# A recurrence in chunks: a head's inverse on the other head's partitions, crossing products among staying ones, masks by GpSimd

## Chip, cores, metric

One core of a Trainium2 chip (of 8 that it has). The time is the device time of one launch of the whole kernel in microseconds; less is better. Median of three runs of the kernel before: 2914.16 us (2910.38 to 2919.11).

## What is computed

Two transformer blocks on 512 tokens of width 1024, in fp32. The first has a mixer with a two-directional recurrence (8 heads of 64) beside a pooling branch, then a product-key expert layer; the second has two feed-forward layers around an attention mixer. The change touches the recurrence alone:

```python
def step(state, inp):                       # 512 steps, each direction
    r_t, w_t, k_t, v_t, kk_t, a_t = inp
    sa = jnp.einsum('bhvk,bhk->bhv', state, -kk_t)
    state = (state * w_t[:, :, None, :] + sa[..., :, None] * (kk_t * a_t)[..., None, :]
             + v_t[..., :, None] * k_t[..., None, :])
    out = jnp.einsum('bhvk,bhk->bhv', state, r_t)
    return state, out
```

## The kernel before

The recurrence (`recurrence`, L1257) runs between the front (projections, decays, keys) and `mixer_out`. It takes the 512 tokens in 8 chunks of 64 and both directions d = 0, 1 side by side. Within a chunk the 64 steps become products of 64x64: the pairwise terms of the chunk, the inverse of a unit triangular matrix, and products with the carried state S. The 8 heads lie in 4 pairs p; of a pair, head h = 0 has partitions 0 to 63 and head h = 1 has 64 to 127. A product therefore uses one quarter of the 128x128 array. It *stays* when its output lies on the partitions of its operands (`own`), and it *crosses* when its output lies on the other head's (`other`).

`tiles` (L1408) is the list of the 8 (pair, head); a named step is 8 products for each direction, 16 in all. Each engine walks through the turns i = -2 to 7 in an order written out by hand: the chunk i is carried through the state (X, D1, X1, Y1, Y2, Y3, S, O), the chunk c = i + 1 is inverted (DD, E, D4, R3, D8, R4, N) and gets its transposes and v (B, K, V, KG), and for n = i + 2 the pairwise terms are made (Lb, L). `PE_STEPS`, `DVE_STEPS` and `ACT_STEPS` (L1290 to L1299) list these steps; from them `counts` makes the semaphore value that each step leaves, on one semaphore for each engine and direction, so that a waiting engine waits for all that stands before that step too.

TensorE (L1395 to L1539) in a turn: C0 and C1, the squares of the near part (`product(C[...], L, near)` and back, step DD); X, `ar` by S; V, the transposes of v, in the first four chunks alone (they cross; by symmetry they serve both directions); E, 128 columns wide, with the transposes of `bk[..., 0]`; D4 with the crossing transposes of `bk[..., 1]`; D1 (S by `ar`, no name of its own); X1; R3 with KG (L of the other head by v, a crossing product, L1473); Y1; D8; R4 of the inverse (L1498); Lb (L1504); Y2 and Y3 between them; N (L1516); L, the wide products of `bk` and `ar` into `head_banks` (L1525), staying and crossing alternately; S and O (128 rows deep, L1535 and L1538). The carried chain of chunk i and the inversion of chunk i + 1 alternate step by step.

VectorE adds and masks out of PSUM: `near` (L1625), `far` (L1635), `L` (L1639, 128x512, strictly past terms), `PP` (L1660, 128x512, terms up to the token itself), the sums of the inverse into RB, pair and RF (L1604, L1609, L1621), the copy of E's second half into RB (L1605), X, Y and S. ScalarE copies results out of PSUM: pair (L1553), v (L1557), near (L1560), TB (L1562), X1 (L1567), KG (L1573), pair again (L1576), NT (L1579). GpSimd adds the identity (`add_identity`, L1382: four operations of 64x256 a chunk), places v into YV (L1358) and splits tiles for the next stage into high and low parts (`split_pool` L1363 and L1365, `split_unit`). The queue of SP loads those tiles: two of the four `pool_again` loads wait for an earlier split (L1342), and the four `w_out_w` loads come behind them (L1345). It also starts the spreading of the bias table (L1338), 2.6 MB.

PSUM has 8 banks: four for each direction. `four(i)` (L1324) gives A = bank 1, D = bank 3, and Q and C change places between banks 0 and 2 from turn to turn.

Of the kernel before, what the change touches and what calls it, by code (L numbers as in the profile page):

```python
# [59 lines left out]
for _name, _n in VECTORS:  # L60
# [6 lines left out]
          ("heads_up0", 128), ("heads_up1", 128), ("low_incl", 64), ("up_incl", 64), ("eye", 64),  # L67
# [1189 lines left out]
def recurrence(nc, ar, bk, v, w_end, consts, o, line, lines, first):  # L1257
# [4 lines left out]
    with ExitStack() as ctx:  # L1262
        signal = Signals(nc, ctx)

        def sb(name, *shape):
# [4 lines left out]
        L, PP = sb("L", 2, PAIRS), [sb(f"PP{n}", 2, PAIRS) for n in range(3)]  # L1270
# [3 lines left out]
        YV = [sb(f"YV{n}", PAIRS, 2) for n in range(2)]  # L1274
# [6 lines left out]
        identity_added = [signal(f"rec_identity_added{d}") for d in range(2)]  # L1281
        spread = signal("bias_spread")
# [11 lines left out]
        DVE_STEPS = (("X", 0, AFTER_FIRST), ("E", 1, EVERY), ("R3", 1, EVERY), ("Y1", 0, EVERY), ("Y2", 0, EVERY), ("R4", 1, EVERY),  # L1294
                     ("near", 2, EVERY), ("Y3", 0, EVERY), ("far", 2, EVERY), ("L", 2, EVERY), ("St", 0, range(1, LAST)), ("S", 0, BUT_LAST),
                     ("O", 0, EVERY),
                     ("PP", 2, EVERY))
        ACT_STEPS = (("DD", 1, EVERY), ("V", 1, range(TURNED)), ("D4", 1, EVERY), ("TB", 1, EVERY), ("X1", 0, EVERY), ("KG", 1, EVERY),
                     ("D8", 1, EVERY), ("N", 1, EVERY))  # L1299
# [27 lines left out]
        def head_banks(i, d, plane):  # L1327

            return banks[:, d, 1 - i % 2:3 - i % 2, :, plane]
# [19 lines left out]
        def _(gp):  # L1349
            def place_v(c):  # L1350
                for d in both:
                    turned_by, chunk = (d, c) if c < TURNED else (1 - d, LAST - c)
                    gp.wait_ge(by_act[turned_by], ACT_AT["V", chunk])
                    if c >= 2:
                        gp.wait_ge(pe_done[d], PE_AT["O", c - 2])
                    for h in both:
                        rows = halves[1 - h]
                        nc.gpsimd.tensor_copy(YV[c % 2][rows, d, :, h], v[rows, :, at(c, d)]).then_inc(v_placed[d], 1)  # L1358
                        gp.wait_ge(v_placed[d], 2 * c + h + 1)
# [16 lines left out]
            def add_identity(c):  # L1376
                for d in both:
                    gp.wait_ge(by_dve[d], DVE_AT["L", c])
                    if c > 0:
                        gp.wait_ge(by_dve[d], DVE_AT["R4", c - 1])  # L1380
                    for h, own in enumerate(halves):
                        nc.gpsimd.tensor_tensor(pair[own, d, :, 1], L[own, d, h], bcast(consts("eye")[own], 1, PAIRS), ALU.add  # L1382
                                                ).then_inc(identity_added[d], 1)

            add_identity(0)
            for c in EVERY:
                if c < LAST:
                    add_identity(c + 1)
                place_v(c)
                if c < PAIRS:  # L1390
                    split_pool(c)
                else:
                    split_unit(c - PAIRS)

        @block.tensor  # L1395
        def _(pe):
# [14 lines left out]
            for i in TURNS:  # L1411
                c, n = i + 1, i + 2
                A, D, Q, C = four(i)
                if inside(c):
                    for d in both:
                        vector("far", c, d)
                        vector("L", c, d)
                        vector("St" if i > 1 else "S", i - 1, d)
                        for p, h, own, _ in tiles:
                            product(C[own, d, p, 0], L[own, d, h, p], near[own, d, p])  # L1420
                        for p, h, own, _ in tiles:
                            mm = product(C[own, d, p, 1], near[own, d, p], L[own, d, h, p])
                        mm.then_inc(pe_done[d], 1)
                if inside(i) and i > 0:
                    for d in both:
                        vector("S", i - 1, d)
                        vector("O", i - 1, d)
                        for p, h, own, _ in tiles:
                            mm = product(D[own, d, p, 0], ar[own, d, 0, p, at(i, d)], S[i % 2][own, d, p])
                        mm.then_inc(pe_done[d], 1)  # L1430
                if inside(c):
                    if c < TURNED:
                        for d in both:
                            vector("PP", c, d)
                            for p, h, own, other in tiles:
                                mm = product(Q[other, d, p, 0], v[own, p, at(c, d)], eye[own])
                            mm.then_inc(pe_done[d], 1)
                    for d in both:
                        pe.wait_ge(identity_added[d], 2 * c + 2)
                        vector("PP", c, d)  # L1440
                        scalar("DD", c, d)
                        scalar("V", c, d)
                        for p, h, own, _ in tiles:
                            mm = product(A[own, d, p], pair[own, d, p, 0], pair[own, d, p, 1:3])
                            side = product(Q[own, d, p, h], bk[own, d, 0, p, at(c, d)], eye[own])
                        mm.then_inc(pe_done[d], 1)
                        side.then_inc(pe_done[d], 1)
                    for d in both:
                        pe.wait_ge(pe_done[d], PE_AT["B", c])
                        for p, h, own, other in tiles:  # L1450
                            mm = product(C[own, d, p, 0], pair[own, d, p, 2], pair[own, d, p, 0])
                            side = product(Q[other, d, p, h], bk[own, d, 1, p, at(c, d)], eye[own])
                        mm.then_inc(pe_done[d], 1)
                        side.then_inc(pe_done[d], 1)
                if inside(i):
                    if i > 0:
                        for d in both:
                            vector("X", i, d)
                            for p, h, own, _ in tiles:
                                product(D[own, d, p, 1], S[i % 2][own, d, p], ar[own, d, 1, p, at(i, d)])  # L1460
                    for d in both:
                        scalar("KG", i, d)
                        scalar("N", i, d)
                        for p, h, own, _ in tiles:
                            mm = product(D[own, d, p, 0], RF[own, d, p], (X if i else KG)[own, d, p])
                        mm.then_inc(pe_done[d], 1)
                if inside(c):
                    for d in both:
                        vector("E", c, d)
                        scalar("TB", c, d)  # L1470
# [2093 lines left out]
```

## Time and profile before

| | |
|---|---|
| median of three runs | 2914.16 us (2910.38 to 2919.11) |
| profiled execution, span | 2913.8 us |
| mean granted TensorE clock | 0.974 |
| the recurrence, by the profile | 174 to 356 us |
| busy over the whole span | TensorE matmuls 2644.0, weight loads 1801.7, VectorE 1881.3, ScalarE 1248.5, GpSimd 762.7 us |
| instruction packets over the span | 119, 1.95 MB |

In the profile PE is TensorE's matmuls, PEld its weight loads, DVE is VectorE, ACT ScalarE and POOL GpSimd. All matmuls of the recurrence have one line, that of the helper `product` (L1406), so they are told apart by their operands: `rec_banks<-near,RB` is written from near and RB. "issue" as the releaser of an idle time means that the engine waited for nothing that the profile shows. A product of fp32 leaves two matmul records and two weight-load records.

### The profile page before, as it was taken

How to read it: one execution, taken by the hardware profiler on the slowest of the kernel's cores; microseconds unless marked ns; L12 is line 12 of the kernel's file. 1: busy time of each engine (PE TensorE's matmuls, PEld its weight loads, DVE VectorE, ACT ScalarE, POOL GpSimd, SP SyncE). 2: the span in 40 equal slices, each digit the busy share in tenths (PEclk: the TensorE clock that was granted, in tenths of full speed). 3: DMA queues.
4: the chain of work that ended last, by engine and by line, in shares of the span. 5: the costliest groups of instructions: out<-in, count | busy, mean ns of one | idle time of the engine just before them, and what ended most of it. 6: DMA issues, size and time to landing. Idle time of an engine off the chain costs nothing. (4 is left out here: it accounts for less than half of the span.)

```text
span 2913.8 us, 44027 instructions
## 1 busy us (share of the span) xinstructions
PE 2644.0 (91%) x16052; PEld 1801.7 (62%) x16052; DVE 1881.3 (65%) x3780; ACT 1248.5 (43%) x2748; POOL 762.7 (26%) x684
## 2 busy tenths in 40 slices
PE   8979999998787888889899899999999999999998
PEld 6669865453333333445555555699866777788876
DVE  7966668768967757976666665576666734555522
ACT  5622244444434343555556553444435455322221
POOL 0223214444444545444444444100000000000000
PEclk9989999999999989999999999999999999999999
DMA  4220128999999999999999999756421211323231
GB/s 159 69 71 22 40 95 314 394 340 422 416 379 420 422 405 422 417 410 419 420 419 418 419 420 420 271 188 181 151 71 56 66 58 62 102 94 94 85 134 49
DMA packets 128591, 714.85 MB, mean 245 GB/s; under 512 B 14232, under 2 KB 17176, under 8 KB 61720
## 3 DMA queue, kind: packets, MB, share of 16 engines
q0 software_dynamic: 73728, 536.90, 45.0%
q1 hardware_dynamic: 53528, 173.37, 17.6%
q8 instruction: 119, 1.95, 0.3%
q10 hardware_dynamic: 1152, 2.10, 0.2%
q14 instruction: 64, 0.52, 0.1%
HBM read 707.07 MB, written 7.86 MB: 245 GB/s over the span
## 5 line engine op out<-in xcount | busy, mean ns | idle before, releaser
L2245 PE MATMUL expert_total<-uv_rows,h 128*128 128x512 f32 x960 | 459.8, 614 | 71.6 <-ACT h L2411 71.0
L2159 POOL DMA_INDIRECT uv_rows<-in_peer_uv,expert_ids x288 | 340.6, 1183 | 418.2 <-PE expert_total L2245 248.3
L2672 DVE CUSTOM_DVE_ANT_0 uv_rows<-uv_rows,h_tok 128x1024 f32<-128x1024 f32 x240 | 291.6, 1224 | 162.7 <-DMA uv_rows<-in_peer_uv,expert_ids 160.0
L2245 PEld LDWEIGHTS expert_total<-uv_rows,h 128*128 128x128 f32 x960 | 174.6, 194 | 315.8 <-ACT h L2411 159.8
L2407 ACT ACTIVATE expert_acts<-expert_dots 128x1 f32<-128x1 f32 x384 | 77.6, 202 | 495.3 <-DVE expert_dots L2672 494.7
L2222 PE MATMUL expert_total<-uv_rows,h 128*128 128x512 f32 x384 | 190.4, 644 | 41.2 <-ACT h L2401 41.2
L2691 DVE TENSOR_TENSOR ffn_half_w_lo<-uv_rows,ffn_half_w_hi 128x1024 fp32r<-128x1024 f32 (+1 forms) x136 | 162.0, 1192 | 81.8 <-ACT ffn_half_w_hi L2431 78.6
L2431 ACT CAST ffn_half_w_hi<-uv_rows 128x1024 fp32r<-128x1024 f32 (+1 forms) x136 | 137.8, 1014 | 113.6 <-PE score_out L2276 63.3
L2222 PEld LDWEIGHTS expert_total<-uv_rows,h 128*128 128x128 f32 x384 | 76.8, 207 | 151.9 <-issue 123.6
L2274 PE MATMUL score_out<-ffn_half_x_hi,ffn_half_w_hi 128*128 128x256 f32 x528 | 167.7, 318 | 0.0
L2664 DVE CUSTOM_DVE_ANT_0 uv_rows<-uv_rows,h_tok 128x1024 f32<-128x1024 f32 x96 | 116.4, 1226 | 73.6 <-DMA uv_rows<-in_peer_uv,expert_ids 73.0
L2411 ACT ACTIVATE h<-const_sb,expert_weights 128x128 f32<-128x128 f32 x384 | 154.3, 402 | 12.5
L2275 PE MATMUL score_out<-ffn_half_x_lo,ffn_half_w_hi 128*128 128x256 f32 x528 | 149.7, 283 | 0.0
L2276 PE MATMUL score_out<-ffn_half_x_hi,ffn_half_w_lo 128*128 128x256 f32 x528 | 149.6, 283 | 0.0
L300 PE MATMUL ffn_in_out<-ffn_h_hi,ffn_in_w_hi 128*128 128x512 f32 x350 | 136.8, 391 | 0.0
L302 PE MATMUL ffn_in_out<-ffn_h_hi,ffn_in_w_lo 128*128 128x512 f32 x350 | 136.4, 390 | 0.0
L301 PE MATMUL ffn_in_out<-ffn_h_lo,ffn_in_w_hi 128*128 128x512 f32 x350 | 136.4, 390 | 0.0
L3009 PE MATMUL mix_out<-h_hi,mix_w_hi 128*128 128x512 f32 x303 | 127.6, 421 | 0.7 <-DVE mix_w_lo L3281 0.7
L2245 PE MATMUL expert_total<-h 128*128 128x512 f32 x212 | 106.3, 625 | 22.7 <-ACT h L2411 22.5
L3011 PE MATMUL mix_out<-h_hi,mix_w_lo 128*128 128x512 f32 x303 | 119.3, 394 | 0.0
L3010 PE MATMUL mix_out<-h_lo,mix_w_hi 128*128 128x512 f32 x303 | 118.8, 392 | 0.0
L2245 PE MATMUL expert_total<-uv_spare,h 128*128 128x512 f32 x216 | 103.9, 603 | 16.4 <-ACT h L2411 16.4
(581 smaller groups left out, 6493.8 us busy)
## 6 DMA issues: line engine op xcount, KB each, us to landing
uv_rows<-in_ffn_w_in SPq DMA_DIRECT2D x88, 512.0 KB, 6.0
ffn_in_w<-in_ffn_w_in SPq DMA_DIRECT2D x43, 512.0 KB, 3.5
mix_w<-in_w_in SPq DMA_DIRECT2D x39, 512.0 KB, 3.5
uv_rows<-in_ffn_w_out SPq DMA_DIRECT2D x32, 512.0 KB, 4.1
last_w<-in_ffn_w_out SPq DMA_DIRECT2D x7, 1408.0 KB, 6.2
w_in<-in_w_in SPq DMA_DIRECT2D x19, 512.0 KB, 3.5
wq_w<-in_peer_wq SPq DMA_DIRECT2D x15, 512.0 KB, 4.8
uv_rows<-in_ffn_w_out SPq DMA_DIRECT2D x16, 384.0 KB, 3.5
```

What stands on the lines that cost most here:

```text
L300: nc.tensor.matmul(out[:, b], high, hi[:, k], start=(k == 0), stop=False)
L301: nc.tensor.matmul(out[:, b], high, lo[:, k], start=False, stop=False)
L2159: nc.gpsimd.indirect_dma_start(out=uv[first + j].rearrange("p a d -> p (a d)"), out_offset=None, in_=uv_tab, in_offset=bass.IndirectOffset ...
L2222: mm = nc.tensor.matmul(total[:, t % 2, half], diag[:, b], v[b][:, half * T:(half + 1) * T], start=False, stop=False)
L2245: mm = nc.tensor.matmul(total[:, t % 2, half], diag[:, b], rows_of(t, at)[:, 1, half * T:(half + 1) * T], start=False, stop=False)
L2274: nc.tensor.matmul(ffn_bank(n), high, x_high, start=(k == 0), stop=False)
L2275: nc.tensor.matmul(ffn_bank(n), high, x_low, start=False, stop=False)
L2276: mm = nc.tensor.matmul(ffn_bank(n), low, x_high, start=False, stop=(k == blocks - 1))
L2411: nc.scalar.activation(diag[:, b], consts("ident"), ACT.Copy, scale=scale_[:, col]).then_inc(diagonals, 1)
L2431: nc.scalar.copy(f_hi[:, j % PARTS, 0:count], f_raw[place][:, 0:count]).then_inc(f_rounded, 1)
L2672: a.tensor_tensor_reduce(out=rows, in0=rows, in1=h_tok[:, t], scale=1.0, scalar=0.0, op0=ALU.mult, op1=ALU.add, accum_out=dot[:, b:b + 1]) ...
L2691: a.tensor_tensor(f_lo[:, j % PARTS, some], f_raw[PLACE[j]][:, some], f_hi[:, j % PARTS, some].bitcast(F32), ALU.subtract).then_inc(f_part ...
```

## The change

**L becomes three tiles.** The wide tile L, which VectorE masked in one operation, is no longer made. For the inverse a staying mask is needed and for KG a plain past. `LB` is the near part in the transposed order, from a step of its own (`bk` by `ar`, crossing, so that **a head's inverse lies on the other head's partitions**; `near`, the former Lb, crosses too). ScalarE copies the wide products raw into `LP`, and **GpSimd masks them there**, both planes in one operation of 128x1024 for each direction; plane 0 serves KG, plane 1 serves O in the place of PP.

**Crossing steps among staying ones.** V goes among C1; X and the transposes of `bk[..., 1]` among E; X1 among D4; near among D8; LB among R4; N among Y3. KG now stays (LP of the other head by v of the other head) and stands alone behind R3. D1 comes behind X1, and ScalarE's copy X1 waits for D1.

**Others.** The second half of E goes into RB by ScalarE. `add_identity` is one operation of 128x256 for each direction. YV has one buffer, so `place_v` waits for O of the chunk before; in GpSimd's order the additions and masks of chunk c stand before the placing and the splits of chunk c - 1.

```diff
-        PE_STEPS = (("DD", 1, EVERY), ("X", 0, AFTER_FIRST), ("V", 1, range(TURNED)), ("E", 1, EVERY), ("B", 1, EVERY), ("D4", 1, EVERY),
-                    ("K", 1, EVERY), ("X1", 0, EVERY), ("R3", 1, EVERY), ("KG", 1, EVERY), ("Y1", 0, EVERY), ("D8", 1, EVERY),
-                    ("Y2", 0, EVERY), ("R4", 1, EVERY), ("Lb", 2, EVERY), ("Y3", 0, EVERY), ("N", 1, EVERY), ("L", 2, EVERY),
-                    ("S", 0, BUT_LAST), ("O", 0, EVERY))
+        PE_STEPS = (("DD", 1, EVERY), ("V", 1, range(TURNED)), ("E", 1, EVERY), ("X", 0, AFTER_FIRST), ("K", 1, EVERY), ("B", 1, EVERY),
+                    ("D4", 1, EVERY), ("X1", 0, EVERY), ("D1", 0, AFTER_FIRST), ("R3", 1, EVERY), ("KG", 1, EVERY), ("Y1", 0, EVERY),
+                    ("D8", 1, EVERY), ("near", 2, EVERY), ("Y2", 0, EVERY), ("R4", 1, EVERY), ("LB", 2, EVERY), ("Y3", 0, EVERY),
+                    ("N", 1, EVERY), ("LP", 2, EVERY), ("S", 0, BUT_LAST), ("O", 0, EVERY))
...
+            def mask_past(c):
+                for d in both:
+                    gp.wait_ge(by_act[d], ACT_AT["LP", c])
+                    past = LP[c % 3][:, d].rearrange("p h a b n -> p (h a) (b n)")
+                    nc.gpsimd.tensor_tensor(past, past, bcast(consts(f"past{d}"), 1, 2 * PAIRS), ALU.mult).then_inc(masked[d], 1)
...
+                for d in both:
+                    if inside(c):
+                        pe.wait_ge(identity_added[d], c + 1)
+                        scalar("LP", c, d)
+                        scalar("DD", c, d)
+                        scalar("V", c, d)
+                    if inside(i) and i > 0:
+                        vector("S", i - 1, d)
+                        vector("O", i - 1, d)
+                    for p, h, own, other in tiles:
+                        if inside(c):
+                            mm = product(A[own, d, p], pair[own, d, p, 0], pair[own, d, p, 1:3])
+                        if inside(i) and i > 0:
+                            met = product(D[other, d, p, 0], ar[own, d, 0, p, at(i, d)], S[i % 2][own, d, p])
+                        if inside(c):
+                            side = product(Q[other, d, p, h], bk[own, d, 1, p, at(c, d)], eye[own])
...
-                        for p, h, own, _ in tiles:
-                            mm = product(C[own, d, p, 1], far[own, d, p], RF[own, d, p])
-                        mm.then_inc(pe_done[d], 1)
+                for d in both:
+                    if inside(i):
+                        vector("Y2", i, d)
+                    if inside(c):
+                        vector("R4", c, d)
+                    for p, h, own, other in tiles:
+                        if inside(i):
+                            mm = product(D[own, d, p, 0], NT[own, d, p], X[own, d, p])
+                        if inside(c):
+                            side = product(C[other, d, p, 1], far[own, d, p], RF[own, d, p])
...
+                if inside(n):
+                    for d in both:
+                        ready("LP", n, d)
+                        for h in both:
+                            ins = copy(LP[n % 3][:, d, h], head_bank(i, d, h))
+                        ins.then_inc(by_act[d], 1)
```

## Rows read from the trace of the kernel before

**Rows 1.** Busy time by stretch, 174 to 356 us: the line of sums.
```profile
sum 182.00, PE 169.30 PEld 163.61 DVE 109.40 ACT 50.29 POOL 51.18; mean PE 18.81 PEld 18.18 DVE 12.16 ACT 5.59 POOL 5.69
```
**Rows 2.** Waits, 172 to 356 us: who waited for whom, us, times, longest.
```profile
POOL near_pair L1382 <- DVE L L1639: 117.1, 8, 18.0
...
PE rec_banks L1406 <- issue: 8.1, 6, 3.5
```
**Rows 3.** Timeline, TensorE: the wide step L in three turns (start, us).
```profile
240.13 1.98 PE L1406 MATMUL rec_banks<-ar,bk 64*64 64x128 f32 x64
...
261.40 0.34 PE L1406 MATMUL rec_banks<-ar,bk 64*64 64x128 f32 x4
...
323.13 1.98 PE L1406 MATMUL rec_banks<-ar,bk 64*64 64x128 f32 x64
```
**Rows 4.** Busy time by stretch: R4, a staying step; D4 with crossing ones.
```profile
257.46:258.39 0.93, 0.93 (x39) 0.93 (x37) 0.85 (x3) 0.00 (x0) 0.00 (x0) 1.00 0.07 18
...
270.85:271.78 0.93, 0.93 (x70) 0.93 (x67) 0.72 (x2) 0.21 (x1) 0.00 (x0) 1.00 0.00 0
```
**Rows 5.** Timeline, TensorE and ScalarE: step N and the copy behind it.
```profile
260.20 0.22 PE L1406 MATMUL rec_banks<-RF,far 64*64 64x64 f32 x1
...
260.97 0.84 ACT L1579 COPY NT<-rec_banks 128x256 f32<-128x256 f32 x2 [3.83 <-PE rec_banks L1406]
```
**Rows 6.** Busy time between stops; instruction queue, 256.41 to 338.13 us (packets, MB).
```profile
256.41:274.63 18.22, 18.22 (x632) 17.76 (x632) 12.71 (x29) 5.11 (x12) 6.44 (x10) 1.00 0.02 4
274.63:296.78 22.15, 21.62 (x761) 21.11 (x760) 15.58 (x36) 6.54 (x16) 6.45 (x10) 1.00 0.02 4
...
q8 instruction: 22, 0.36, 1.8%
```
**Rows 7.** Busy time by stretch around two stops; last columns clock, DMA share, GB/s.
```profile
294.26:295.28 1.02, 1.02 (x65) 1.02 (x55) 0.76 (x2) 0.93 (x3) 0.00 (x0) 1.00 0.06 16
295.28:296.78 1.50, 0.97 (x33) 0.83 (x29) 0.94 (x3) 0.08 (x1) 0.00 (x0) 1.00 0.00 0
296.78:297.89 1.11, 1.11 (x38) 1.11 (x39) 0.00 (x0) 0.65 (x2) 0.00 (x0) 1.00 0.00 0
297.89:299.23 1.34, 1.34 (x54) 1.34 (x51) 1.07 (x3) 0.09 (x1) 0.00 (x0) 1.00 0.06 12
...
273.38:274.63 1.25, 1.25 (x71) 1.16 (x65) 0.26 (x1) 1.20 (x3) 0.00 (x0) 1.00 0.00 0
```
**Rows 8.** Groups by line and shape, 172 to 356 us: busy us, mean ns, idle before.
```profile
L1639 DVE TENSOR_TENSOR L<-rec_banks,const_sb 128x512 f32<-128x512 f32 x16 | 11.1, 692 | 3.5 <-PE rec_banks L1406 3.5
...
L1553 ACT COPY near_pair<-rec_banks 128x512 f32<-128x512 f32 x16 | 9.4, 586 | 53.0 <-PE rec_banks L1406 53.0
...
L1625 DVE TENSOR_TENSOR near<-rec_banks,const_sb 128x256 f32<-128x256 f32 x16 | 6.8, 425 | 4.2 <-PE rec_banks L1406 3.6
...
L1573 ACT COPY KG<-rec_banks 128x256 f32<-128x256 f32 x16 | 6.0, 378 | 2.3 <-PE rec_banks L1406 1.8
...
L1382 POOL TENSOR_TENSOR near_pair<-L,const_sb 64x256 f32<-64x256 f32 x32 | 23.9, 746 | 118.9 <-DVE L L1639 117.1
...
L1365 POOL TENSOR_TENSOR pool_lo<-pool_again,pool_hi 128x512 fp32r<-128x512 f32 x4 | 5.1, 1268 | 0.3
```
**Rows 9.** Timeline, TensorE: the first wide step; the first E.
```profile
175.04 3.50 PE L1406 MATMUL rec_banks<-ar,bk 64*64 64x128 f32 x62
...
181.64 0.44 PE L1406 MATMUL rec_banks<-near_pair 64*64 64x128 f32 x4 [0.28 <-ACT v_kept L1557]
```
**Rows 10.** Busy time by stretch and timeline, TensorE: stops beside transfers.
```profile
233.09:238.23 5.14, 5.14 (x127) 5.14 (x129) 2.09 (x5) 0.75 (x2) 0.00 (x0) 0.69 0.02 3
...
227.86:230.74 2.88, 2.88 (x134) 2.82 (x129) 1.33 (x4) 1.95 (x5) 0.00 (x0) 1.00 0.76 263
...
192.43 0.79 PE L1406 MATMUL rec_banks<-near,RB 64*64 64x64 f32 x9 [3.51 <-issue]
...
233.09 1.65 PE L1406 MATMUL rec_banks<-near,RB 64*64 64x64 f32 x25 [2.28 <-issue]
```

More of the change, by code:

```diff
@@ L1421, in _ @@
+                if inside(c):
+                    for d in both:
+                        pe.wait_ge(pe_done[d], PE_AT["K", c])
                         for p, h, own, _ in tiles:
-                            mm = product(C[own, d, p, 1], near[own, d, p], L[own, d, h, p])
+                            mm = product(Q[own, d, p, h], bk[own, d, 0, p, at(c, d)], eye[own])
                         mm.then_inc(pe_done[d], 1)
+                for d in both:
+                    if inside(i):
+                        scalar("KG", i, d)
+                        vector("X", i, d)
+                    for p, h, own, other in tiles:
+                        if inside(c):
+                            mm = product(C[own, d, p, 0], pair[own, d, p, 2], pair[own, d, p, 0])
+                        if inside(i):
+                            side = product(D[other, d, p, 0], RF[own, d, p], (X if i else KG)[own, d, p])
+                    if inside(c):
+                        mm.then_inc(pe_done[d], 1)
+                    if inside(i):
+                        side.then_inc(pe_done[d], 1)
@@ L1424, in _ @@
                 if inside(i) and i > 0:
                     for d in both:
-                        vector("S", i - 1, d)
-                        vector("O", i - 1, d)
+                        pe.wait_ge(pe_done[d], PE_AT["X1", i])
                         for p, h, own, _ in tiles:
-                            mm = product(D[own, d, p, 0], ar[own, d, 0, p, at(i, d)], S[i % 2][own, d, p])
-                        mm.then_inc(pe_done[d], 1)
[L1431 to L1442, printed above, removed]
-                        for p, h, own, _ in tiles:
[L1444 to L1465, printed above, removed]
+                            mm = product(D[own, d, p, 1], S[i % 2][own, d, p], ar[own, d, 1, p, at(i, d)])
@@ L1492, in _ @@
                         mm.then_inc(pe_done[d], 1)
-                if inside(c):
-                    for d in both:
+                for d in both:
+                    if inside(c):
                         scalar("D8", c, d)
                         vector("R3", c, d)
-                        for p, h, own, _ in tiles:
+                    if inside(n):
+                        vector("near", n, d)
+                    for p, h, own, other in tiles:
+                        if inside(c):
                             mm = product(A[own, d, p, 0], pair[own, d, p, 0], pair[own, d, p, 1])
+                        if inside(n):
+                            side = product(Q[other, d, p, 1], bk[own, d, 0, p, at(n, d)], ar[own, d, 0, p, at(n, d)])
+                    if inside(c):
```

182 lines of the change are left out of this document (101 added, 81 removed).

## Prediction

> **What bounds the kernel now.** I first cut the span into stretches. The change touches one stage, the recurrence, from about 174 to 356 us of 2913.8; everything after it needs its output, so what the stage gains or loses passes to the end one for one. Inside the stage TensorE is at work nearly all the time: 169.3 of 182 us against 109 for VectorE, 50 for ScalarE and 51 for GpSimd [rows 1]. The waits say the same from the other side: the long ones belong to GpSimd and ScalarE, which wait for TensorE or for VectorE; TensorE waits for another engine hardly at all, its one long entry is "issue", 8.1 us in 6 pieces [rows 2].
>
> So TensorE's order of work is the clock of the stage. The wide product of a turn starts at 240.13, at 261.40 and, three turns later, at 323.13 [rows 3]: 21.3 us for the turn that still transposes v, then 20.6 a turn.
>
> Next, what a step costs. A step here is one named group of products for both directions, 16 products of 64x64; a product leaves two matmul and two weight-load records. A step that stays on its own halves takes 0.93 us for its 32 matmul records, as in the stretch 257.46 to 258.39 [rows 4]; counts there hold some records of neighbours. Where products that stay and products that cross to the other half are interleaved, 0.93 us hold twice as many, as in D4 with the crossing transposes [rows 4]. That is the rate the change wants to use more. Counted so, a turn before is 21 steps (the 128-wide ones count double), 19.6 us. The missing microsecond is two things: TensorE waits 0.26 us after N for ScalarE's copy (N starts at 260.20, the copy at 260.97, the next step at 261.40 [rows 3, 5]), and it stops now and then for "issue".
>
> That second thing decides this case. Three of its stops end at 256.41, 274.63 and 296.78. Between them the trace counts 632+632 and 761+760 records of matmuls and weight loads, five and six times 253 [rows 6]. From 256.41 to 338.13 the instruction queue moved 22 packets [rows 6], one in 3.7 us, which is the time of 253 records at the plain rate (64 in 0.93). So TensorE's program comes in blocks, one packet each, and a stop stands at a block's edge. How long must a block last? Before the stop that ends at 296.78 the queue moves its packet from 294.26 to 295.28, and work resumes 1.50 us after it; then 1.11 us pass until the next packet starts at 297.89 [rows 7]. Sum: 1.11 + 1.02 + 1.50 = 3.6 us from one edge to the next. At 274.63 the last part is only 1.25 us [rows 7], which makes it 3.4. I take **3.5 us as the floor of a block**, 3.4 to 3.9 as its ends (3.9 with the packet of 1.34 us [rows 7]). A block of plain steps lasts 4 x 0.93 = 3.7 us and hides it; a block of interleaved steps lasts less and cannot.
>
> The Trainium skill, "Runtime: NRT & Kernel Launch", section "Instruction fetch mechanics", says that instructions come in 16 KiB blocks of 256 and that fetching is hidden because the sequencer dispatches slower than blocks arrive. The trace agrees on the block and not on the hiding: work stood still at the edges above. By that rule the change would give what the first rival below gives.
>
> **The change, part by part.** *TensorE, time.* Interleaving takes away X, E's transposes with it, X1, N and V as steps of their own, but KG no longer rides on R3, and LB is one new step, which rides on R4. I count 18 steps in a turn instead of 21: 2.8 us less of pure array time.
>
> *TensorE, program.* LB adds 16 products to every chunk: 352 become 368 products, 1408 become 1472 records, 5.57 become 5.82 blocks a turn.
>
> *TensorE, new waits.* From the hand-off in rows 5 (0.30 us after the last product, plus the copy): E now stands right behind C1, without X between, and waits for the 0.59 us copy [rows 8] of the pair: 0.77 + 0.59 + 0.05 - 0.93 = 0.48 us. While c < 4 it waits for V too, which ScalarE copies (0.37) after both pair copies: 0.77 + 2 x 0.59 + 0.37 + 0.05 - 0.93 = 1.45 us; before, V's wait was 0.28 [rows 9]. N rides on Y3 and so stands right behind R4, whose sum VectorE makes in 0.42 [rows 8]: 0.31 us. N to LP stays 0.26. In front of S and C0 I leave 0.1 in all.
>
> *A steady turn, block by block* (from C0, in us). C0, C1, wait, two thirds of E+X+K: 3.6. The rest, B, D4+X1: 2.5, floor 3.5. D1, R3, KG, Y1: 3.7. D8+near, Y2, half of R4+LB: 2.3, floor 3.5. The other half, wait, Y3+N, wait, half of LP: 2.9, floor 3.5. Three quarters of a block with the rest of LP, S and O: 3.0. Sum **20.8**; without the floor 18.0. The same table for the kernel before (C0, C1, X, part of E: 4.2; rest and D4: 3.3, floor 3.5; X1, R3+KG, Y1: 2.8, floor 3.5; D8 to Lb 3.7; Y3, N, L 4.0; S, O 1.9) also gives **20.8**, against 20.6 measured, since a queue of dispatched work smooths an edge a little. So a steady turn changes by nothing: what interleaving saves on the array is waited for at the edges. Three turns are of this kind: 0.
>
> *Turns with v.* By the same table 22.1 after, less 0.3 for the smoothing, against 21.3 measured: +0.5, three times: +1.5. The two filling turns: LB stands alone in the first, between 0.93 (a step) and 1.75 us (half of the 3.50 that the wide step takes there at the low clock [rows 9]): +1.4; the second gets the V wait without a gain: +0.5. The turn before the last saves two steps and gets the waits: -0.5. The last turn only swaps D1 and X1 in a chain that waits for both: 0. Sum **+2.9 us**.
>
> *Other engines.* VectorE loses L (2 x 0.69), the masks PP (of the same size) and the copy into RB (2 x 0.42, as its other 128x256 operations) and gains LB (2 x 0.43) [rows 8]: about 2.7 us less a turn, not on the path, as TensorE did not wait for it. ScalarE gains four 128x512 copies at 0.59 and two 128x256 at 0.37 [rows 8], 3.1 us, late in the turn when it was idle: 0. GpSimd does two additions instead of four (0.75 each) and two masks of 1024 elements; 256 cost 0.75 and 512 cost 1.27 [rows 8], so 2.3 by that slope to 3.0 by four times the small one, 4.6 to 6.0 a turn. The first reader of a mask is KG of the next turn, over 11 us after LP starts; LP's products, copies and both masks take 2.4 + 6.0 = 8.4: hidden by 3 us. No SP transfer is added or removed in the stage, but the splits that release them stand behind the masks and start 5 to 7 us later.
>
> The profiled execution's span is 2913.8, 0.4 below the median of the runs shown. So 2914.16 + 2.9: **2917**.
>
> **Rivals.** *Delivery is hidden.* If blocks arrive in time after all, steady turns fall to 18.0 and turns with v to 18.9: -2.6 x 3 - 2.4 x 3, the others about +1: 14 us, **2900**. For it: the rate in rows 4. Against: rows 6 and 7, where far fewer interleaved steps already run into the edge. 0.08. It is what the Trainium skill's rule, cited above, would make of it.
>
> *Two more disturbed edges* (slower). While the w_out tiles come in at 263 GB/s, an instruction packet waits: TensorE stands until 233.09 and then needs 5.14 us for a block at a clock of 0.69 [rows 10]; in all 2.3 + 1.4 = 3.7 us. The same happens under the bias transfer, until 192.43 [rows 10]. After, edges are reached sooner and these transfers move against the program. If two more edges fall into them, 2 x 3.7 + 2.9: **2924.5**. One is not enough to pass 0.3%; two are. 0.15.
>
> *The masks are late.* Decides if each takes over 4.5 us; every further us costs 2 us a turn, at 5 some 7 us in all, 2924. Nothing in rows 8 comes near: 0.03. *The interleaving does not overlap* (not what the change says): 24 steps, 2.8 us more in seven turns, 2934. Rows 4 speak against it: 0.02.
>
> **Numbers.** The forecast has 0.72. Measurements of this kernel tell 0.3%, 8.7 us, from no change. The floor's ends move it: at 3.4 and with full smoothing a steady turn is 20.0 and one with v 21, about 4 us less in all; at 3.9 some 1.2 us more in six turns, 7 more. That is 2913 to 2924. Upwards the range goes on to 2927 for the disturbed edges; downwards to 2906, where the floor costs only half of what I put down and the first rival begins. Faster: 0.08 and a tail of 0.02. Slower: 0.20. Same: 0.70.
>
> **What would show it.** Right: turns stay at 20 to 21 us; "issue" on TensorE grows from 8 us to 20 or more, at edges 253 records apart; two instruction packets more in the stage; VectorE about 20 us less busy. Wrong: turns near 18 us with no stop longer than now (first rival), KG waiting for GpSimd (masks), or clock below 0.9 in stretches where it is 1.00 now.

## The result, and the profile after

The changed kernel takes **2933.72 us** (median; 2929.15 to 2934.95), the kernel before 2913.86 in the runs beside it: ratio **1.0064**, 95% interval 1.0052 to 1.0076. In a later comparison on one chip (below) the same two stood at 1.0051 (1.0038 to 1.0065). So the change makes the kernel 14 to 20 us slower; 2917 was forecast, and 2927 was the upper end.

In the profile of the changed kernel (2929.15 us, span 2927.3) the recurrence, counted from its first matmul to the end of its last, takes 190.6 us, from 174.2 to 364.8; counted so it took 181.2 before. First the busy time of that stretch before and after (us of the stretch; PE, PEld, DVE, ACT, POOL busy; clock, DMA share, GB/s), then that of three steady turns after:

```profile
174.00:355.20 181.20, 169.29 (x5664) 163.59 (x5664) 108.97 (x247) 50.29 (x120) 51.18 (x80) 0.97 0.09 30
```
```profile
174.20:364.80 190.60, 156.19 (x5920) 146.03 (x5920) 99.02 (x215) 72.37 (x168) 77.81 (x80) 0.99 0.10 29
...
254.08:277.37 23.29, 18.89 (x744) 17.64 (x743) 12.71 (x29) 8.83 (x20) 9.78 (x10) 1.00 0.02 4
277.37:300.84 23.47, 19.16 (x745) 17.83 (x743) 13.69 (x29) 8.71 (x20) 9.74 (x10) 1.00 0.02 5
300.84:324.34 23.50, 18.78 (x743) 17.73 (x741) 14.18 (x29) 8.74 (x20) 9.75 (x10) 1.00 0.01 4
```

The matmuls are busy for 13.1 us less, yet the stage is 9.4 us longer: a steady turn takes 23.4 us where it took 20.6 [rows 3]. Matmul and weight-load records are 2 x 5920 = 11840; before there were 2 x 5664 = 11328. The difference, 512, is the new step LB in eight chunks, and two blocks of 256. The instruction queue moved two packets more in the stage, first before, then after (packets, MB, share):

```profile
q8 instruction: 45, 0.74, 1.7%
```
```profile
q8 instruction: 47, 0.77, 1.7%
```

The waits of TensorE between 172 and 368 us (us, times, longest) answer to [rows 2]:

```profile
PE rec_banks L1414 <- issue: 19.4, 26, 2.1
PE rec_banks L1414 <- ACT v_kept L1592: 4.7, 4, 1.3
PE rec_banks L1414 <- DVE ar L1699: 4.2, 5, 1.1
...
PE rec_banks L1414 <- DVE S L1690: 2.3, 4, 0.8
```

Two things meet the eye. "issue" has grown from 8.1 us in 6 pieces to 19.4 in 26, as forecast. And TensorE now waits for VectorE's S and O (ar), 6.5 us in all (0.9 before), where the prediction left 0.1. The timelines of VectorE and GpSimd at the end of one turn (start, us) show why:

```profile
310.30 0.42 DVE L1690 TENSOR_TENSOR S<-rec_banks,S 128x256 f32<-128x256 f32 x1 [0.72 <-PE rec_banks L1414]
310.75 1.87 DVE L1692 TENSOR_TENSOR S<-S,w_end 128x256 f32<-128x256 f32 x1
312.55 0.41 DVE L1690 TENSOR_TENSOR S<-rec_banks,S 128x256 f32<-128x256 f32 x1
312.99 2.12 DVE L1692 TENSOR_TENSOR S<-S,w_end 128x256 f32<-128x256 f32 x1
...
309.97 4.86 POOL L1388 TENSOR_TENSOR LP<-LP,const_sb 128x1024 f32<-128x1024 f32 x2 [2.54 <-ACT LP L1623]
```

The two masks run from 309.97 to 314.83. In that time VectorE's sums with an operand in PSUM take 0.42 us as ever; the product of S and the ends, both in SBUF, takes 1.87 and 2.12. Over the stage, the product before, the product after, and the mask (busy us, mean ns of one):

```profile
L1647 DVE TENSOR_TENSOR S<-S,w_end 128x256 f32<-128x256 f32 x12 | 6.9, 572 | 0.4
```
```profile
L1692 DVE TENSOR_TENSOR S<-S,w_end 128x256 f32<-128x256 f32 x12 | 18.4, 1534 | 0.4
...
L1388 POOL TENSOR_TENSOR LP<-LP,const_sb 128x1024 f32<-128x1024 f32 x16 | 38.3, 2419 | 14.8 <-ACT LP L1623 14.8
```

This is a cause that offers itself: a slower VectorE, a TensorE that waits for it, longer turns. The experiments put little or nothing of the time down to it.

The stops at the edges of TensorE's program, next. One block of the changed kernel, cut at its two stops (303.10 and 307.19) and at the instruction packet between, in the columns of the first fence; then the two stops in the timeline of TensorE:

```profile
303.10:304.42 1.32, 1.31 (x62) 1.32 (x66) 0.66 (x2) 0.00 (x0) 0.00 (x0) 1.00 0.00 0
304.42:305.65 1.23, 1.06 (x71) 0.95 (x64) 1.13 (x4) 0.00 (x0) 0.00 (x0) 1.00 0.06 13
305.65:307.19 1.54, 0.35 (x22) 0.21 (x13) 1.32 (x4) 0.37 (x1) 1.17 (x2) 1.00 0.00 0
```
```profile
303.11 0.97 PE L1414 MATMUL rec_banks<-X,NT 64*64 64x64 f32 x25 [0.94 <-issue]
...
307.20 0.27 PE L1414 MATMUL rec_banks<-RF,far 64*64 64x64 f32 x1 [1.19 <-issue]
```

1.32 + 1.23 + 1.54 = 4.1 us from edge to edge, 1.19 of it the stop. The same three parts were 3.6 us in the block of [rows 7].

I read every edge of the stage in this way: TensorE's records in order of their start, an edge at every 256th, a *stop* where the record at the edge starts more than 0.1 us after the one ahead of it. Instructions that only wait have a record too and count towards the 256, some three in a block, so that about 253 matmuls and weight loads lie between two edges, as the prediction counted. Worked out from the records of each run (the runs are explained below; "records" are matmuls and weight loads, "blocks" is their number by 256; the last three numbers are the parts as above, means over blocks that end in a stop and hold one packet):

```
kernel                          records  blocks  stage   edges with  us a    block with a stop:
                                                  us      a stop      block   us  = to packet + packet + rest
before                           11328    44.25   181.2   10 of 44    4.02    4.13  1.68 1.03 1.42
changed                          11840    46.25   190.6   32 of 46    4.03    3.88  1.34 1.13 1.41
changed, again (g3)              11840    46.25   195.1   34 of 46    4.13    4.03  1.52 1.09 1.41
masks behind S (e1)              11840    46.25   190.3   38 of 46    4.02    3.99  1.48 1.10 1.41
masks behind S (g4)              11840    46.25   191.2   37 of 46    4.04    4.01  1.59 1.02 1.39
masks behind S (h3)              11840    46.25   192.0   35 of 46    4.06    4.01  1.47 1.15 1.40
near, LB, N alone (e3)           11840    46.25   186.1   27 of 46    3.94    3.96  1.39 1.16 1.41
v among C1 in every turn (e4)    12096    47.25   190.5   37 of 47    3.95    3.91  1.43 1.08 1.41
v twice (h2)                     12608    49.25   205.5   43 of 49    4.08    4.03  1.49 1.14 1.40
before + 64 records (f1)         11840    46.25   184.2   20 of 46    3.90    3.77  1.27 1.11 1.39
before + 128 records (f2)        12352    48.25   195.5   29 of 48    3.96    3.88  1.33 1.17 1.38
```

Before, a stop stood at 10 of 44 edges, two of them long ones under large transfers, and most blocks were as long as their work. After, it stands at 32 of 46. The blocks hold less work and last as long as ever, 4.03 us, and there are two more of them: a steady turn, 5.8 blocks, takes 5.8 x 4.03 = 23.4 us. The same kernel can differ from profile to profile: in g3 its stage took 195.1 us.

```profile
174.30:369.40 195.10, 159.46 (x5920) 149.06 (x5920) 98.61 (x215) 72.58 (x168) 77.79 (x80) 0.97 0.09 28
```

### The profile page after: what moved, and what is told of

The parts are those of the page before. It is cut to its first block and busy times, and to the rows that moved or that the text cites. A ratio compares the mean times of both kernels' runs of the same rounds, so it can differ in the third digit from the quotient of the medians.

```text
span 2927.3 us, 44596 instructions
## 1 busy us (share of the span) xinstructions
PE 2635.3 (90%) x16308; PEld 1786.6 (61%) x16308; DVE 1870.9 (64%) x3748; ACT 1270.2 (43%) x2796; POOL 785.2 (27%) x684
## 5 line engine op out<-in xcount | busy, mean ns | idle before, releaser
L2286 PE MATMUL expert_total<-h 128*128 128x512 f32 x212 | 107.0, 629 | 20.6 <-ACT h L2452 20.6
```

The costliest lines, as they stand in the source:

```text
L2286: mm = nc.tensor.matmul(total[:, t % 2, half], diag[:, b], rows_of(t, at)[:, 1, half * T:(half + 1) * T], start=False, stop=False)
```

## The experiments

**The masks' place.** First the cause that offered itself: GpSimd is held back until S is written (e1), or each mask is cut in four (e2).

```diff
             def mask_past(c):
+                if c >= 2:
+                    for d in both:
+                        gp.wait_ge(by_dve[d], DVE_AT["S", c - 2])
                 for d in both:
```


> The changed kernel, but GpSimd begins the two masks of chunk c only when VectorE has written the state S of chunk c - 2. Theory (the port): while a 128x1024 mask runs on GpSimd, VectorE's product S by ends (both operands in SBUF) stands still, 1.87 and 2.12 us in place of 0.50, and TensorE waits for O and S behind it. Then S by ends is back at 0.4 to 0.75 us in every turn, the turns that start at 254, 277 and 301 us fall from 23.3 to 23.5 us to 20.8 to 21.4, the waits of TensorE for S and O (2.3 + 4.2 us) go, the recurrence ends 10 to 13 us earlier (352 to 355), and the time is 2918 to 2924. Rival (delivery alone): the turns are long because of TensorE's instruction blocks, and the wait for S only covers a stop that would come anyway; then S by ends is short, but the turns stay above 22.8 and the time above 2929. Rival (masks late): the masks, 3 us later, make KG wait for GpSimd; time as now or more.

```diff
-                    nc.gpsimd.tensor_tensor(past, past, bcast(consts(f"past{d}"), 1, 2 * PAIRS), ALU.mult).then_inc(masked[d], 1)
+                    for k in range(4):
+                        ins = nc.gpsimd.tensor_tensor(past[:, 2 * k:2 * k + 2], past[:, 2 * k:2 * k + 2],
+                                                      bcast(consts(f"past{d}"), 1, 2), ALU.mult)
+                    ins.then_inc(masked[d], 1)
```


> The changed kernel, but each 128x1024 mask is four operations of 128x256, at the same place in GpSimd's order. Theory (the port, held for one whole instruction of GpSimd at a time): S by ends waits for at most the rest of one quarter, some 0.7 us by the addition of the same size (726 ns), so it takes 0.5 to 1.3 us; the turns fall to 21.3 to 22.3, the time to 2922 to 2928. If what slows VectorE is the two engines' share of SBUF bandwidth, and not a lock for each instruction, S by ends stays at 1.5 to 2.1 us and the time at 2932 to 2935.

Measured: 2928.42 us with the masks behind S, ratio to before 1.0041 (1.0028 to 1.0055); 2927.61 with quarters, 1.0044 (1.0033 to 1.0055). The product of S, of the first and of the second kernel, and the waits of TensorE in the first:

```profile
L1695 DVE TENSOR_TENSOR S<-S,w_end 128x256 f32<-128x256 f32 x12 | 5.3, 441 | 0.4
```
```profile
L1695 DVE TENSOR_TENSOR S<-S,w_end 128x256 f32<-128x256 f32 x12 | 6.6, 553 | 0.4
```
```profile
PE rec_banks L1417 <- issue: 23.0, 30, 2.1
PE rec_banks L1417 <- ACT v_kept L1595: 4.6, 4, 1.3
...
PE rec_banks L1417 <- DVE ar L1702: 1.1, 1, 1.1
```

The product is back at 441 ns (553 between quarters), and the waits for S and O have gone from 6.5 us to 1.1. So the masks did hold VectorE, one whole instruction of GpSimd at a time; a shared bandwidth, the rival of e2, would have left 1.5 to 2.1 us between quarters. But "issue" rose from 19.4 to 23.0, and the stage takes 190.3 us as it did. 2928.42 lies between the two forecasts of e1, 2918 to 2924 and above 2929. Whether the whole kernel gained is hard to say from two separate comparisons (2933.72 against 2928.42, with kernels before of 2913.86 and 2916.04), so both kernels ran once more side by side (g3 and g4).

> The changed kernel as it is, on the same chip as the next run: 16 to 20 us above the kernel before.

> The changed kernel with the masks behind S, again, beside the changed kernel: by the theory of the port 4 to 7 us less than it (three turns took 2.4 us less, and there are six such turns with S). Rival (the wait for S only covers a stop that would come anyway): within 2 us of it.

Measured: 2930.44 us (1.0051, 1.0038 to 1.0065) and 2930.31 (1.0045, 1.0031 to 1.0060). The 4 to 7 us that the theory of the port forecast aren't there: the lock is real, and most of its price is hidden behind stops that come anyway. A price of 2 or 3 us can't be excluded: five runs of each scatter by 3 to 7 us, and the stage in the profile of g4 is 3.9 us shorter than in that of g3 (191.2, 195.1), where e1 showed no difference. A wait that stood in the trace with its releaser, its mechanism and 6.5 us was not what most of the loss hung on.

**Array time or blocks.** Now the other way: give array time back without touching the number of instructions. near, LB and N get loops of their own (e3; shown for N, alike for the others):

```diff
-                for d in both:
-                    if inside(i):
-                        vector("Y2", i, d)
-                    if inside(c):
-                        vector("R4", c, d)
-                    for p, h, own, other in tiles:
...
+                if inside(c):
+                    for d in both:
+                        vector("R4", c, d)
+                        for p, h, own, other in tiles:
+                            side = product(C[other, d, p, 1], far[own, d, p], RF[own, d, p])
+                        side.then_inc(pe_done[d], 1)
```


> The kernel with the masks behind S, and in it near, LB and N are no longer interleaved with D8, R4 and Y3 but stand alone behind them: the same products, the same instructions and semaphores, three steps of 0.93 us for each turn that now share no time with another. Theory (a block of TensorE's program has a floor of some 3.5 us): the turn is bound by its blocks, so most of the added array time fills stops; a steady turn grows by 0.3 to 0.9 us, the time by 2 to 6 us against the kernel with the masks behind S, and the idle time put down to issue falls by half or more. Rival (the array's time binds): 2.8 us more a turn, 17 to 20 us in all.

Measured: 2924.80 us, 1.0030 (1.0014 to 1.0046), no slower than the interleaved one beside it (2928.42). Stage and waits:

```profile
173.70:359.80 186.10, 167.11 (x5920) 158.75 (x5920) 86.58 (x215) 72.34 (x168) 76.63 (x80) 0.98 0.09 30
```
```profile
PE rec_banks L1417 <- issue: 10.0, 18, 1.8
```

The matmuls are busy 10.7 us longer than with the masks behind S (156.4), "issue" falls from 23.0 to 10.0, and the stage is even 4 us shorter. The 17 to 20 us more of the rival are excluded; the 2 to 6 us more of the theory did not come either. Interleaving these three steps buys nothing. The array's time is not the bound.

**Doses of records.** The reverse: more instructions and no more array time, first on the changed kernel with the masks behind S (e4: transposes of v that nobody reads, in the four turns that have none), then on the kernel before (crossing products among R4, f1, and among D8 too, f2; R4 then waits for the copy KG, and Lb for the added step, but no new wait of TensorE over 0.15 us comes of it in f1).

```diff
-                            if c < TURNED:
-                                side = product(Q[other, d, p, 0], v[own, p, at(c, d)], eye[own])
+                            side = product(Q[other, d, p, 0], v[own, p, at(c, d)], eye[own])
```


> The kernel with the masks behind S, and in it the crossing transposes of v among C1 are also issued in the last four chunks (nobody reads them there): 64 records more in each of four turns, in a quarter of the array that is idle. Theory (floor of a block): a quarter of a block more, 0.9 us in each of the four turns, some 3.5 us in all against the kernel with the masks behind S. Rival (only the array's time counts): nothing, within 1 us.

```diff
+                        scalar("KG", c, d)
+                        for p, h, own, other in tiles:
                             mm = product(A[own, d, p, 0], pair[own, d, p, 0], pair[own, d, p, 1])
+                            side = product(Q[other, d, p, 1], ar[own, d, 0, p, at(c, d)], bk[own, d, 0, p, at(c, d)])
                         mm.then_inc(pe_done[d], 1)
+                        side.then_inc(pe_done[d], 1)
```


> The kernel before, with 16 crossing products of ar by bk that nobody reads issued among the staying products of R4, in a quarter of the array that is idle there: 64 records more for each chunk, as many as the step LB of the change adds, and no array time if only the array counts. Theory (delivery of TensorE's blocks, and a block with a stop at its edge lasts 3.8 to 3.9 us on the mean and not the 3.5 of the prediction): a quarter of a block more in each turn, not hidden, 0.5 to 1.0 us a turn, 4 to 7 us in all; two edges more in the stage, and stops of 14 to 18 us in all where there were 8. Rival (array time alone): within 1.5 us of the kernel before.

> The same with the 16 products issued among D8 too: 128 records more for each chunk. Theory (delivery): half a block more in each turn, 1.2 to 2.2 us a turn, 9 to 15 us in all, so 2923 to 2930 where the kernel before takes 2915; stops of 22 to 30 us. Rival (array time alone): within 2 us of the kernel before.

Measured: e4 2929.05 us, 1.0047 (1.0032 to 1.0062), 0.6 above the kernel without the dose; that is where the rival put it, but the forecast of 3.5 is inside the uncertainty of the two too, so this run decides nothing. f1 **2923.40**, 1.0026 (1.0016 to 1.0037); f2 **2931.61**, 1.0053 (1.0040 to 1.0067), where the kernel before took 2916.44. That is 7.0 and 15.2 us. The stage of f1, the stage of f2, and the stops of f2:

```profile
174.80:359.00 184.20, 170.52 (x5920) 163.44 (x5920) 109.03 (x247) 50.40 (x120) 51.28 (x80) 0.98 0.10 30
```
```profile
174.10:369.60 195.50, 171.64 (x6176) 163.04 (x6176) 108.82 (x247) 50.45 (x120) 51.21 (x80) 0.99 0.09 28
```
```profile
PE rec_banks L1406 <- issue: 19.4, 22, 1.5
```

Matmul time is that of the kernel before within 2.4 us (169.3), VectorE, ScalarE and GpSimd work as they did; only the records differ, and 64 a chunk cost 7.0 us by the medians (4.7 to 10.8 by the interval), 128 cost 15.2. 64 is as many as the change adds with LB. The stops grew less than was forecast, to 10.2 us in f1 (14 to 18 was said) and 19.4 in f2 (22 to 30). And the single profile of f1 has only 3.0 us of the loss in the stage (184.2 against 181.2); another 3.1 us were lost between 2180 and 2260 us (worked out from the starts of the same matmuls in both traces), where f3 below, which has no dose, lost as much. In f2 the stage has 14.3 of it, so f2 is the firmer of the two.

**Waits on top of blocks?** The changed kernel was still some 6 us slower than f1, with equal records and less array time. It also waits four times for the copy of v. So that wait was taken away (h1), and a larger dose was given (h2), beside a control (h3).

```diff
                         for p, h, own, other in tiles:
                             product(C[own, d, p, 0], LB[own, d, p], near[own, d, p])
+                            if c < TURNED:
+                                side = product(Q[other, d, p, 0], v[own, p, at(c, d)], eye[own])
...
+                    if c < TURNED:
+                        for d in both:
+                            ready("V", c, d)
+                            copy(v[:, :, at(c, d)], Q[:, d, :, 0]).then_inc(by_act[d], 1)
                     for d in both:
                         ready("DD", c, d)
```


> The changed kernel with the masks behind S, and V interleaved with C0 instead of C1, ScalarE copying v ahead of C1's result, so that E need not wait for the copy of v. Theory (waits come on top of the blocks, since the next block is only fetched when the last edge has been passed): the four waits of 1.15 us fall to 0.3 or less, and 3 to 4.6 us go. Rival (blocks alone): the stops at the edges take the time over, within 1.5 us of the control.

```diff
+                        scalar("LP", c, d)
                         for p, h, own, other in tiles:
                             product(C[own, d, p, 0], LB[own, d, p], near[own, d, p])
+                            product(Q[other, d, p, 0], v[own, p, at(c, d)], eye[own])
```


> The changed kernel with the masks behind S, and the transposes of v issued among C0 too in all eight chunks and among C1 in the last four: 64 records more in each of four turns, 128 more in each of the other four, three blocks in all, in quarters of the array that are idle. Theory (blocks bind the changed kernel too): 3 blocks of 3.8, 8 to 12 us above the control, and 49 edges in the stage where there are 46. Rival (these turns are bound by waits on other engines around C0 and C1, which take the records in): 0 to 3 us.

> The control for the two runs beside it: the changed kernel with the masks behind S, 11 to 14 us above the kernel before.

Measured: control 2929.19 us, 1.0045 (1.0031 to 1.0059); without the wait for v 2931.34, 1.0049 (1.0034 to 1.0064); with the dose **2940.57**, 1.0082 (1.0068 to 1.0096). Waits of TensorE without the wait for v, the stops of the control, then the stage and the stops of the dose:

```profile
PE rec_banks L1417 <- issue: 24.2, 29, 2.4
...
PE rec_banks L1417 <- ACT near_pair L1595: 3.0, 8, 0.4
PE rec_banks L1417 <- ACT LP L1626: 1.3, 4, 0.4
PE rec_banks L1417 <- DVE LB L1677: 1.2, 1, 1.2
```
```profile
PE rec_banks L1417 <- issue: 25.0, 31, 1.9
```
```profile
172.90:378.40 205.50, 160.88 (x6304) 148.44 (x6304) 86.01 (x215) 72.51 (x168) 76.69 (x80) 0.99 0.09 27
```
```profile
PE rec_banks L1417 <- issue: 31.0, 37, 2.3
```

The 4.6 us of waiting for v are gone, and the time does not fall. But other waits fill the place (near_pair from 1.5 to 3.0, LP 1.3, LB 1.2); the stops do not, at 24.2 us against 25.0. TensorE's waits on other engines add up to 8.7 us in h1 and 9.9 in h3, so h1 moved the waiting and took little of it away: it doesn't decide whether waits come on top of the blocks. Three blocks more cost 11.4 us, 3.8 a block, in the 8 to 12 that were expected. With that the changed kernel is bound by its blocks too; e4's small dose can have been lost in the scatter.

**Transfers in the stage.** A packet is late while large transfers run [rows 10]. The bias table's spreading goes to the front, behind the last weight load; in g1 and g2 the w_out loads also come first in the queue of SP. f3 and g1 are the kernel before with this edit, f4 the changed kernel with quartered masks, g2 that with near, LB and N alone as well.

```diff
+            W = line.shape[1]
+            sp.dma_start(bass.AP(lines.tensor, 0, [[P * W, 8], [W, P], [1, W]]),
+                         bass.AP(line.tensor, 0, [[W, 8], [0, P], [1, W]])).then_inc(bias_spread, 16)
             for i in range(PAIRS):
                 sp.wait_ge(bonuses, i + 1)
...
+            for u in range(OUT_RING):
+                sp.dma_start(first.raw[:, u], first.source(u)).then_inc(units_in[u], 16)
             for j in range(PAIRS):
                 if j >= 2:
                     sp.wait_ge(pool_parted, j - 1)
```


> The kernel before, with the spreading of the bias table issued in the front, behind its last weight load, and no longer at the start of the recurrence. Theory (a packet of TensorE's program is late while this table moves): the stop of 3.5 us that ends at 192.43 goes, the front stays as long as it is, 3 to 5 us less in all. Rival (the edge stops anyway, or the front's own stores wait for the table): within 1.5 us of the kernel before, or slower.

> The changed kernel with quartered masks, and with the bias table spread in the front. Theory: packets that took 1.9 to 2.6 us under the table's transfer take 0.9 to 1.4; 1.5 to 3 us less than with quartered masks alone, whose ratio was 1.0044, so 1.0033 to 1.0039; still slower than the kernel before, since the steady turns have 64 records more. Rival (nothing else than the transfer kept the changed kernel from gaining): as fast as the kernel before or faster.

> The kernel before with the bias table spread in the front, and with the four loads of w_out tiles first in the queue of SP in the recurrence, ahead of the pool loads. Theory (a packet of TensorE's program is late while large transfers run): the stops around 225 and 233 us go as well; in the profile the recurrence takes 173 to 176 us in place of 181.0, and the time is 3 to 7 us below the kernel before. Rival (the stops only change their place, to the start of the stage): 175 to 178 us and within 2 us of moving the table alone.

> The changed kernel with quartered masks at their place, near, LB and N standing alone, the bias table spread in the front and the w_out loads first. Theory: with the masks' price and the late packets gone what is left is 64 records more in each turn, 7 us by the dose, less the 3 to 6 us that the early transfers give: 2 to 5 us above the kernel before, ratio 1.000 to 1.002. Rival (the masks still cost VectorE as they stand beside S): 1.003 or more.

Measured: f3 2914.69, 0.9993 (0.9984 to 1.0002), not told from the kernel before; f4 2925.81, 1.0036 (1.0022 to 1.0049); **g1 2913.23, 0.9988 (0.9979 to 0.9996)**; g2 2922.28, 1.0020 (1.0011 to 1.0028). The stages of f3 and g1:

```profile
175.30:351.30 176.00, 168.12 (x5664) 162.13 (x5664) 109.04 (x247) 50.30 (x120) 51.28 (x80) 0.99 0.06 16
```
```profile
174.30:352.40 178.10, 168.19 (x5664) 161.93 (x5664) 109.00 (x247) 50.46 (x120) 51.17 (x80) 0.99 0.05 16
```

g1's stage takes 178.1 us in place of 181.2, where 173 to 176 was expected. g1 is the only kernel here that beats both, by 3.5 us, in its forecast of 3 to 7; that its second step, the order of the loads, adds anything to f3 isn't shown, as the intervals of the two overlap. f3 fell short of its 3 to 5 us; of its stage, 176.0 us, 5.2 less, the kernel kept 1.8. f4 came out as forecast (1.0033 to 1.0039), g2 at the upper end of 1.000 to 1.002. The best of the changed kind, g2, is still 5.5 us behind the kernel before, with the two blocks more.

## Why the prediction was wrong

*Right: what bounds the stage.* Stops 256 records apart (253 without the waits), "issue" from 8.1 to 19.4 us (20 or more was said), two packets more, and the array time that interleaving saves waited for at the edges, as e3 shows. The Trainium skill, "Runtime: NRT & Kernel Launch", section "Instruction fetch mechanics", calls that fetching hidden; h2, with 11.4 us for three blocks of idle-quarter products, is against it, and the rival of 2900 with it.

*The step that failed: "I take 3.5 us as the floor of a block".* It was put together from two stops of the kernel before: 1.11 + 1.02 + 1.50, and 1.25 for the last part once. Over the 32 blocks of the changed kernel that end in a stop the parts are 1.34, 1.13 and 1.41, **3.88** in all, and 3.77 to 4.03 in the other kernels that press on the floor. 3.5 is a short block, not the usual one: 7 of the 32 are shorter, and the median is 3.78. So the line "a steady turn changes by nothing" fell with it: three steady turns grew from 61.7 us [rows 3] to 70.3, by 8.5 of the stage's 9.4. The text had 3.9 as its other end and priced it at 1.2 us a turn. That is too little by its own table, where at 3.9 five of the six lines stand on the floor (3.6 and 3.7 too): 1.7 a turn, 22.5 us, against the 23.4 measured. Its 2.9 + 7 = 9.9 for the stage is near the measured 9.4 by luck: six turns were to share it, and three took nearly all, while the part up to the fourth wide product became shorter (63.9 us from the first matmul, 66.2 before). The check that seemed to speak for 3.5, the same table giving 20.8 for the turn before against 20.6 measured, could not tell: there most blocks last as long as their work (34 of 44 edges without a stop), so the floor hardly entered. And "a steady turn changes by nothing" priced LB's records at zero; f1 puts 7.0 us on as many, f2 15.2 on twice as many, 3.5 and 3.8 a block.

*The range.* It reached 2924 for a floor of 3.9 and 2927 for disturbed edges, never for both. With the floor at what it usually is, no room was left for what differs from run to run: g3 has the same code and a stage of 195.1 us where the first profile has 190.6.

*The masks.* KG did not wait for GpSimd, as was said. That VectorE's S could be held by a mask was not seen: GpSimd's operations were only checked against their own first reader. It cost 6.5 us of waiting, and no time that the runs tell from none. VectorE was to be 20 us less busy; it was 10 (109.0 to 99.0), and 22.6 less once the masks stood behind S (86.3).

*The waits.* For v 1.45 us each was said, and 4.7 us in four were measured, 1.2 each. Without them h1 was no faster, but other waits had come in their place, so whether the +0.5 a turn was an overcharge stays open. N to LP and R4 to N stayed small.

*Outside the stage.* The profile of the changed kernel ends 13.5 us later, 4.1 more than the stage lost. 1.6 of it is the start of the next stage, at a granted clock of 0.66 in that profile; g3, of the same code, has 1.00 there (clock is the third column from the end). The rest lies further on, in stages that the change does not touch.

```profile
365.60:370.60 5.00, 5.00 (x14) 3.82 (x15) 2.50 (x5) 0.00 (x0) 0.00 (x0) 0.66 0.79 281
```
```profile
370.20:375.20 5.00, 5.00 (x18) 3.46 (x19) 3.43 (x7) 0.38 (x1) 0.00 (x0) 1.00 0.80 284
```

*Left open.* f1 has the records of the changed kernel and a stage of 184.2 us, against 190.3 to 192.0 with the masks behind S. Its blocks with a stop last 3.77 us against 4.0, nearly all of it in the part from the edge to the next packet, 1.27 against 1.5. What delays the packet there wasn't found; taking away the waits for S and O, or the wait for v, did not change it. One rival is untested: TensorE's waits on other engines add up to 3.0 us in f1 and to 9.4 to 9.9 with the masks behind S, a difference of just the size of these 6 us, and no run here took them away as a whole. So of the 14 to 20 us that the change costs, the experiments account for the two blocks, some 7 to 8 us; the cause of the rest stays open.

## What to carry to other kernels

Where a stage consists of thousands of small products, count the records between stops first: here every 256 cost close to 4 us however fast the array worked, so saving array time bought nothing, and records added in idle quarters of the array cost 3.5 to 3.8 us for every 256. A floor is sized from all the edges that hit it, not from two of them, and a table that reproduces a kernel that seldom touches the floor does not confirm it. A wait with a clear culprit may still be worth little: of two such waits that were taken away here, 6.5 and 4.6 us, stops took the place of most of the first and other waits that of the second. So the sum of all waits is to be compared, and not the one entry.

## What was not expected of the hardware

VectorE's product of two SBUF operands took 1534 ns on the mean beside GpSimd's 128x1024 masks, 441 without them and 553 beside quarters of them, while its sums with one operand in PSUM stayed at 0.42 us in the same microseconds. Nine of the ten products that started under a mask ended 0.28 us behind that mask's end. The Trainium skill, "SBUF — State Buffer", section "SBUF: two separate sides", calls the shared pair of ports an exclusive lock held for a whole instruction, taken by VectorE when both inputs are in SBUF and GpSimd reads SBUF too; the trace agrees, with these 0.28 us. And a transfer of 2.6 MB moved out of the stage shortened it by 5.2 us and the kernel by no more than 1.8: in that profile the stage began 1.3 us later, and 3.1 us were lost between 2180 and 2260 us, in a stage that the change does not touch.
